# The first norm of a transformer kernel taken chunk by chunk: modulation rows in pairs, and the context's sums moved into the attention

**Profiler page.** One profiled execution on the slowest core, in us unless ns is written; L12 is line 12 of the kernel. 1 busy time (PEld: TensorE's weight loads), 2 busy tenths in 40 slices (PEclk: granted clock), 3 DMA queues, 4 the chain that ended last, 5 costly groups with the idle time before them and its releaser, 6 DMA issues.

```text
span 2031.2 us, 28103 instructions
## 1 busy us (share of the span) xinstructions
PE 1904.1 (94%) x10810; PEld 1651.1 (81%) x10810; DVE 1387.5 (68%) x2062; ACT 700.5 (34%) x963; POOL 113.9 (6%) x76
## 2 busy tenths in 40 slices
PE   1977899899999999999999999999999999889998
PEld 1956888888887888878888888888888889679998
DVE  7898899876666676677666666776665227766654
ACT  2663466422222223333322222232222214434442
POOL 2002000100000110112000001100000110010000
PEclk9978799899999999999999999999999999998999
DMA  9865754443444443433434434434433233224544
GB/s 368 310 228 106 216 212 163 156 156 130 149 148 142 153 167 132 148 135 114 147 133 155 147 139 157 165 127 155 143 136 123 86 113 137 94 94 142 177 167 156
DMA packets 75752, 316.02 MB, mean 156 GB/s; under 512 B 19060, under 2 KB 22904, under 8 KB 56344
## 3 DMA queue, kind: packets, MB, share of 16 engines
q1 hardware_dynamic: 75136, 314.15, 44.2%
q10 hardware_dynamic: 536, 0.79, 0.1%
HBM read 313.86 MB, written 1.06 MB: 155 GB/s over the span
## 4 chain that ended last, share of the span: by engine, by line
PE 80%; DVE 13%; ACT 3%; issue 3%; POOL 1%; DMA 1%; SPq 0%; DVEq 0%; ACTq 0%; POOLq 0%
PE acc L1629 76%; DVE Wl L981 2%; PE psN L1629 2%; DVE tmp L967 1%; ACT Wh L573 1%; DVE psGT L1016 1%; DMA afirst<-in_ada_w 1%; DVE XT L967 1%; DVE Hl L967 1%; DVE psGT L1019 1%; DVE Wl L1047 1%; DVE psGT L1022 1%; POOL tmp L499 1%; PE psGT L1629 0%; DVE small L1223 0%
## 5 line engine op out<-in xcount | busy, mean ns | idle before, releaser
L1629 PE MATMUL acc<-Hh,Wh 128*128 128x256 f32 (+1 forms) x2464 | 831.6, 337 | 28.7 <-DVE Hl L967 18.9
L1629 PE MATMUL acc<-Hl,Wh 128*128 128x256 f32 (+1 forms) x2464 | 821.7, 333 | 0.0
L1629 PE MATMUL acc<-Hh,Wl 128*128 128x256 f32 (+1 forms) x2464 | 821.4, 333 | 0.0
L981 DVE TENSOR_TENSOR Wl<-raw,Wh 128x2048 fp32r<-128x2048 f32 (+1 forms) x207 | 433.4, 2094 | 232.7 <-ACT Wh L573 232.3
L1629 PEld LDWEIGHTS acc<-Hh,Wh 128*128 128x128 f32 x2464 | 473.7, 192 | 85.8 <-issue 20.7
L1629 PEld LDWEIGHTS acc<-Hl,Wh 128*128 128x128 f32 x2464 | 473.9, 192 | 44.7 <-issue 0.7
L1629 PEld LDWEIGHTS acc<-Hh,Wl 128*128 128x128 f32 x2464 | 473.7, 192 | 43.9
L573 ACT ACTIVATE Wh<-raw 128x2048 fp32r<-128x2048 f32 (+1 forms) x207 | 361.0, 1744 | 323.1 <-PE acc L1629 306.6
L1629 PE MATMUL acc<-hidh,Wh 128*128 128x512 f32 (+1 forms) x770 | 270.2, 351 | 0.9 <-DVE Wl L981 0.9
L1629 PE MATMUL acc<-hidl,Wh 128*128 128x512 f32 (+1 forms) x770 | 269.2, 350 | 0.0
L1629 PE MATMUL acc<-hidh,Wl 128*128 128x512 f32 (+1 forms) x770 | 269.2, 350 | 0.0
(11 more groups left out here) (241 smaller groups left out, 1256.0 us busy)
## 6 DMA issues: line engine op xcount, KB each, us to landing
raw<-in_ffn_up SPq DMA_DIRECT2D x88, 1024.0 KB, 4.9
graw<-in_mod_w SPq DMA_DIRECT2D x144, 512.0 KB, 5.6
raw<-in_ffn_down SPq DMA_DIRECT2D x64, 704.0 KB, 4.0
graw<-in_ada_w SPq DMA_DIRECT2D x32, 512.0 KB, 6.0
raw<-in_odd_in SPq DMA_DIRECT2D x16, 1024.0 KB, 4.9
raw<-in_even_in SPq DMA_DIRECT2D x12, 1024.0 KB, 7.3
raw<-in_conv_in SPq DMA_DIRECT2D x12, 1024.0 KB, 4.9
afirst<-in_ada_w SPq DMA_DIRECT2D x8, 1024.0 KB, 13.1
```

What stands on the lines that cost most here:

```text
L981: nc.vector.tensor_tensor(Wl[:, half, 0:f], raw[:, slot, 0:f], Wh[:, half, 0:f].bitcast(f32), ALU.subtract)\
L1629: return nc.tensor.matmul(out, lhsT, rhs, start=start, stop=stop)
```

**Timings so far.**

| | us |
|---|---|
| median of 3 runs | 2028.62 |
| lowest, highest | 2027.99, 2035.21 |
| the profiled execution | 2032.98 |
| its span (first to last instruction) | 2031.2 |

**Task.**

```python
c_act = silu(c)
for l in range(2):                                   # l = 0 even, l = 1 odd
    mod = c_act @ ada_w[l] + ada_b[l]                # 3 * 1024 values
    shift, scale, gate = split(mod, 3)
    h = rms_norm(x, norm_g[l]) * (1 + scale) + shift # over the 1024 channels of a token
    y = even_mixer(h, ...) if l == 0 else odd_mixer(h, ...)
    x = x + gate * y
```

**Patch.**

- The eight loads of first rows bring chunk i together with chunk i+8 (shift and scale of the same channels) instead of chunks 2i and 2i+1. In SP's list `ident` moves behind `XT`, the first two weight tiles move ahead: tile 0 before the fifth pair of rows, tile 1 before the sixth.
- Each pair of rows is followed at once by its bias and by `(1 + scale) * norm_g` for that chunk (`pair_ready`).
- The squares of `x` are two instructions of four chunks into `xr`; PE sums all eight chunks; POOL's additions are gone from this norm. One instruction multiplies the whole of `x` by the spread reciprocal root (`n_t`); ACT applies scale and shift per chunk into `y0` and copies it to `Hh`, DVE subtracts to get `Hl`.
- DVE's order is: pairs 0, 1, 2, the mean, pair 3, the multiplication, split of tile 0, pair 4, four lows, split of tile 1, pair 5, low 4, pair 6, low 5, pair 7, lows 6 and 7.
- PE takes chunks 0 to 3 for tile 0, then for tile 1, then chunks 4 to 7 for both tiles as they come.
- The context's squares are two ACT instructions beside attention units 3 and 5, its sums 8 matmuls each behind units 5 and 7, its mean and its power stand with those of the attention's output. The norm of odd_in squares and adds 256 columns and takes one power.
- The second modulation round of even_out moves from its tile to the place of the first.

```diff
-                sp.dma_start(afirst[i][:, :, :], A["ada_w"][2 * i:2 * i + 2, :, :].rearrange("n p k -> p n k")).then_inc(a_loaded[i], 16)
+                sp.dma_start(afirst[i][:, :, :], A["ada_w"][i:i + KC + 1:KC, :, :].rearrange("n p k -> p n k")).then_inc(a_loaded[i], 16)
 ...
-            sp.dma_start(ident[:, :], A["ident"]).then_inc(ld_ident, 16)
             load_first(1)
             sp.dma_start(XT[:, :, 0:LAT], A["x_t"]).then_inc(ld_x, 16)
+            sp.dma_start(ident[:, :], A["ident"]).then_inc(ld_ident, 16)
             load_first(2)
             load_first(3)
+            load(0)
             load_first(4)
-            load(0)
+            load(1)
             load_first(5)
             load_first(6)
             load_first(7)
-            load(1)
 ...
-                if name == "odd_in":
-                    power(rctx[:, :], means[:, 2:4], 2).then_inc(n_pow, 1)
 ...
             power(rstd[:, 0:8], means[:, 0:8], 8).then_inc(ot_rstd, 1)
+            power(rctx[:, :], means[:, 16:18], 2).then_inc(n_pow, 1)
 ...
# ACT, the start
-            for k in range(KC):
-                square("even_in", k)
-            split(0)
-            norm("even_in")
+            for h in range(2):
+                nc.scalar.activation(xr[:, 4 * h:4 * h + 4, :], XT[:, 4 * h:4 * h + 4, 0:LAT], ACT.Square).then_inc(n_sq, 4)
+            split(0)
+            act.wait_ge(n_t, KC)
+            for k in range(KC):
+                if k == 3:
+                    split(1, early=True)
+                act.wait_ge(pair_ready, k + 1)
+                if k >= 4:
+                    act.wait_ge(h_ready, H0["even_in"] + k - 3)
+                nc.scalar.activation(y0[:, k % 4, :], xr[:, k, :], ACT.Identity, scale=ada[:, 0, KC + k:KC + k + 1], bias=ada[:, 0, k:k + 1])\
+                    .then_inc(y_ready, 1)
+                act.wait_ge(y_ready, k + 1)
+                nc.scalar.activation(Hh[:, k, 0:LAT], y0[:, k % 4, :], ACT.Copy).then_inc(n_hi, 1)
# ACT, beside the attention
+                if u in (3, 5):
+                    h = u // 2 - 1
+                    act.wait_ge(ld_ctx, 16)
+                    act.wait_ge(lru_xc, 4)
+                    nc.scalar.activation(ev[:, 8 + 8 * h:12 + 8 * h, :], XT[:, 4 * h:4 * h + 4, LAT:TOK], ACT.Square).then_inc(ctx_sq, 1)
# DVE, residual
-                    if s.name != "even_out" or t > 0:
+                    if s.name != "even_out" or t > 1:
                         modulation_of(s, t, u, i)
# DVE, the start
+            pair_of_rows(0)
+            pair_of_rows(1)
+            pair_of_rows(2)
+            dve.wait_ge(n_ss, 1)
+            nc.vector.tensor_scalar(means[:, 0:2], psN[:, 0:2], 1.0 / D, EPS, ALU.mult, ALU.add).then_inc(n_mean, 1)
+            pair_of_rows(3)
+            dve.wait_ge(n_spread, 1)
+            nc.vector.tensor_tensor(xr, XT[:, :, 0:LAT], psN[:, 0:LAT].rearrange("p (a n) -> p a n", a=1).to_broadcast([P, KC, LAT]), ALU.mult)\
+                .then_inc(n_t, KC)
+            split(0)
+            pair_of_rows(4)
+            for k in range(4):
+                first_low(k)
+            split(1, early=True)
+            pair_of_rows(5)
+            first_low(4)
+            pair_of_rows(6)
+            first_low(5)
+            pair_of_rows(7)
+            first_low(6)
+            first_low(7)
# DVE, behind the attention
+            dve.wait_ge(ctx_ss, 2)
+            nc.vector.tensor_scalar(means[:, 16:18], psG[:, 0:2], 1.0 / D, EPS, ALU.mult, ALU.add)
             dve.wait_ge(ot_ss, 4)
             nc.vector.tensor_scalar(means[:, 0:8], psN[:, LAT:LAT + 8], 1.0 / P, EPS, ALU.mult, ALU.add).then_inc(ot_mean, 1)
             modulation_of(S["even_out"], 0, 0, 0, ejunk)
+            modulation_of(S["even_out"], 1, 1, 0, ejunk)
# PE, in the attention
+            def context_sums(h):
+                pe.wait_ge(ctx_sq, h + 1)
+                for c in range(4):
+                    for b in range(2):
+                        ins = nc.tensor.matmul(psG[:, b:b + 1], ev[:, 8 + 8 * h + c, b * P:(b + 1) * P], ones[:, 0:1],
+                                               start=(h == c == b == 0), stop=(h == 1 and c == 3), skip_group_check=True)
+                ins.then_inc(ctx_ss, 1)
 ...
                     turn(a, u)
+                    if a is diff and u in (5, 7):
+                        context_sums(u // 2 - 2)
# PE, the start
+            for k in range(KC):
+                if k % 4 == 0:
+                    pe.wait_ge(n_sq, k + 4)
+                ins = sum_of("even_in", xr[:, k, :], k == 0, k == KC - 1)
+            ins.then_inc(n_ss, 1)
 ...
+            pe.wait_ge(lo_ready, s.n0 + 1)
+            for k in range(4):
+                pe.wait_ge(h_ready, H0["even_in"] + k + 1)
+                chunk(0, k)
+            pe.wait_ge(lo_ready, s.n0 + 2)
+            for k in range(4):
+                chunk(1, k)
+            for k in range(4, KC):
+                pe.wait_ge(h_ready, H0["even_in"] + k + 1)
+                for t in range(2):
+                    last = chunk(t, k)
+                    if k == KC - 1:
+                        last.then_inc(tile_done, 1)
```

More of the change, by code:

```diff
@@ L166, in build @@
         otsq = xc
+        y0 = OT
+        xr = tmp[:, :, :].rearrange("p a (b n) -> p (a b) n", b=2)
         ejunk = view("ejunk", 24 * KB, [P, D])
@@ L218, in build @@
         c_tanh = sem("c_tanh")
+        ctx_sq, ctx_ss = sem("ctx_sq"), sem("ctx_ss")
+        pair_ready, y_ready = sem("pair_ready"), sem("y_ready")
         b_half, sp_done, lru_sq, lru_u, lru_sg, lru_h = (sem(x) for x in ("b_half", "sp_done", "lru_sq", "lru_u", "lru_sg", "lru_h"))
@@ L272, in build @@
         NORMS = {n: i for i, n in enumerate(["even_in", "odd_in", "ffn0_up", "conv_in", "ffn1_up", "ffn2_up", "gqa_kv", "ffn3_up"])}
-        SUMMED = {"even_in": 6, "odd_in": 3, "ffn0_up": 3, "conv_in": 6, "ffn1_up": 5, "ffn2_up": 6, "gqa_kv": 6, "ffn3_up": 3}
+        SUMMED = {"even_in": 0, "odd_in": 3, "ffn0_up": 3, "conv_in": 6, "ffn1_up": 5, "ffn2_up": 6, "gqa_kv": 6, "ffn3_up": 3}
         SUM0 = {n: sum(SUMMED[m] for m in NORMS if NORMS[m] < NORMS[n]) for n in NORMS}
-        SQ_TOK = {n: LAT if n in ("even_in", "ffn3_up") else TOK for n in NORMS}
+        SQ_TOK = {n: LAT if n in ("even_in", "odd_in", "ffn3_up") else TOK for n in NORMS}
         H_ORDER = ["even_in", "even_out", "odd_in", "odd_out", "ffn0_up", "conv_in", "conv_out", "ffn1_up", "ffn2_up",
@@ L601, in square @@
                 i, c = NORMS[name], slice(0, SQ_TOK[name])
-                if name == "odd_in" and k == 0:
-                    act.wait_ge(ld_ctx, 16)
                 if k >= 6 and SUMMED[name] == 3:
@@ L1305, in _, with pair_of_rows @@
             link(stt(cfirst[:, :], ctanh[:, :], 1.0, cfirst[:, :], ALU.add, ALU.mult))
-            for i in range(KC):
+            def pair_of_rows(i):
                 dve.wait_ge(a_loaded[i], 16)
-                if i == KC - 1:
-                    split(0)
                 if i >= 2:
@@ L1318, in _, with first_low @@
                     dve.wait_ge(ld_vec, 16)
-                take_modulation(2 * i, 2, i, True)
-            ada_out(0)
-            norm("even_in")
+                dve.wait_ge(g_done, 2 * i + 2)
+                nc.vector.tensor_tensor(ada[:, 0, i:i + KC + 1:KC], gres[i % 2][:, 0:2], vec[:, COL["ada_b"] + i:COL["ada_b"] + i + KC + 1:KC],
+                                        ALU.add).then_inc(g_taken, 1)
+                dve.wait_ge(g_taken, i + 1)
+                sc = ada[:, 0, KC + i:KC + i + 1]
+                stt(sc, sc, 1.0, V("norm_g", i), ALU.add, ALU.mult).then_inc(pair_ready, 1)
+            def first_low(k):
+                dve.wait_ge(n_hi, k + 1)
+                nc.vector.tensor_tensor(Hl[:, k, 0:LAT], y0[:, k % 4, :], Hh[:, k, 0:LAT].bitcast(f32), ALU.subtract).then_inc(h_ready, 1)
+            pair_of_rows(0)
[19 more added lines that the diff above has]
+            first_low(7)
             def final_scale():
@@ L1879, in _, with chunk @@
             pe.wait_ge(ld_ident, 16)
-            norm("even_in")
-            s = S["even_in"]
-            for t in range(s.tiles):
+            for k in range(KC):
[3 more added lines that the diff above has]
+            ins.then_inc(n_ss, 1)
+            pe.wait_ge(n_rstd, 1)
+            for b in range(QB):
+                ins = spread(psN[:, b * P:(b + 1) * P], rstd, b)
+            ins.then_inc(n_spread, 1)
+            s = S["even_in"]
+            def chunk(t, k):
+                for j in range(2):
+                    last = three(acc[t][j][:, 0:LAT], (s.n0 + t) % SPLIT, j * KC + k, Hh[:, k, 0:LAT], Hl[:, k, 0:LAT], k == 0, k == KC - 1)
+                return last
+            pe.wait_ge(lo_ready, s.n0 + 1)
[11 more added lines that the diff above has]
+                        last.then_inc(tile_done, 1)
+            for t in range(2, s.tiles):
                 pe.wait_ge(lo_ready, s.n0 + t + 1)
@@ L1895, in _ @@
                 for k in range(KC):
-                    if t == 0:
```

(1 more changed line is left out.)

**Estimate beforehand.** DVE, beside a full DMA queue, bounds the start until 37.6 us, and DVE the attention. Terms +6.1+3.7-5.8=+4.0 put the profiled run at 2037.0 and the median at 2032.6 us, range 2022 to 2038.5.

**Outcome.** Run time stayed within half a per cent, up by 0.24%.

| | before | after |
|---|---|---|
| median of 11 runs, us | 2028.62 | 2035.82 |
| lowest, highest | 2027.99, 2035.46 | 2034.04, 2037.67 |
| the profiled execution, its span | 2032.98, 2031.2 | 2034.32, 2032.5 |

The ratio after to before is 1.0024, with an interval of 1.0013 to 1.0034: a quarter of a per cent slower, no change by the bound of the prediction, with the sign that its sum had. The forecast was 2032.6, inside a range of 2022 to 2038.5.

What follows compares the result with a forecast made beforehand.

Steps and rivals of the forecast that it cites:

- The start: Up to even_in's tile 2: its weight load waits behind a later sixteenth dot, costing +6.1 us (bounds +1, +8.3).
- The flight: At the start, from lamb's issue to landing of even_in's third weight tile, raw(2): taken as 10.0 us.
- Sums at 0.23 a record: PE's one-column sum matmuls: 32 records at the start take 7.4 us, 16 in the attention 3.7.
- the rival with the quicker clock: Short flight: raw(2) takes 7.0 us, a faster PE clock cuts the last context sums to 1.9; total -0.8, 2027.8; chance 0.20.
- Behind turn 7: Even attention's end: 8 context-sum matmuls ahead of the last mix, on the path, +3.7 us (bounds 1.9, 4.0).
- The second modulation: even_out's second modulation, moved into DVE's 2.91 us idle time before the spread, just fits: 0 to +0.5 us.
- even_out: Without the second modulation at its old place, tile 3 follows tile 2 directly; even_out ends 5.3 us earlier.
- The norm: odd_in's norm without the context: sums save 1.8 us, power 0.69, -2.5 in all.
- the sign that I gave: Expected in the changed kernel's norm of odd_in: one power of 2.7 us.
- The cap: odd_in's tile 1 lands at 207.0 in a full queue, leaving -5.8 of 7.8 us (bounds -5.0, -7.8).
- the slower rival: Mask-load queue starts with even_out's input and caps the second half: only -0.8 remains, total +9.0, 2037.6; chance 0.18.
- Sum: Whole kernel: start +6.1, context sums +3.7, capped second half -5.8, together +4.0 us.

Runs made afterwards that it cites:

- Experiment 3: Changed kernel with even_in's third and fourth weight tiles and two modulation rows loaded ahead of SP's wait for the sixteenth dot; ratio 0.9990.
- experiment 4: Changed kernel with even_in's third weight tile issued ahead of lruw and t5in, still behind SP's wait for the sixteenth dot; ratio 1.0011.
- experiment 5: Changed kernel with the context squares two units earlier and the context sums behind turns 3 and 5 instead of 5 and 7; ratio 1.0012.
- Experiment 2: Kernel before with the context sums, earlier second modulation of even_out and shorter norm of odd_in, but the old start; ratio 1.0002.
- experiment 1: Kernel before with the new start alone, all else as it was; ratio to before 1.0038.
- 6: Changed kernel with the load of odd_in's tile 1 ahead of the second group of mask loads, which goes out with the third; ratio 1.0020.
- 8: Kernel before with one edit: DVE's split of odd_in's tile 1 ahead of the means of odd_in's norm; ratio 0.9997.
- experiment 12: Kernel of 11 with the start's second split later on ACT (behind the fourth chunk's copy) and DVE (behind the sixth row pair); 2022.12 us, ratio 0.9946.
- 10: Changed kernel: even_in weight tiles ahead of SP's wait, context sums behind turns 3 and 5, odd_in tiles 1 and 2 ahead of masks, masks later; 2023.26 us, ratio 0.9937.
- 11: Kernel of 10 with the fourth row pair and first split in DVE's wait for the sums, tile 0's last chunks ahead of tile 1's; 2023.18 us, ratio 0.9945.

**Why the prediction was right, step by step.**

- **The start, +6.1: 6.2 at the last turn.** The sixteenth dot was put at 47.1 and came at 45.8, above all because the power took 1.58, beside a dot of 1.23, and not 2.69. The flight was put at 10.0 and took 10.2, tile 2's start at 61.2 and came at 60.3, and its length at 7.1, where it took 7.7. That the sum came out to 0.1 is in part luck: tile 2 started 0.9 earlier than put and took 0.6 longer, and the lag grew by 0.3 more up to the last turn. Experiment 3 shows that SP's wait is the cause, experiment 4 that lruw's megabyte is a quarter of the flight. Without the new second half the start cost 7.4, within the upper bound of 8.3.
- **Sums at 0.23 a record: right.** 32 took 6.96 and 16 took 3.41, though PE had been summing without a gap from 15.75; the rival with the quicker clock is out. **Behind turn 7, +3.7: 3.4**, and nothing behind turn 5; experiment 5 gives 3.3 back.
- **The second modulation, 0 to +0.5:** it fits; 0.7 was lost beside it to PE's slow clock, in the spread and the matmuls ahead of it, which I had not counted. Experiment 2 loses nothing there.
- **even_out, -5.3: -4.9** (the last residual lags 5.4 after 10.4), and -5.2 in experiment 2.
- **The norm, -2.5: -4.9.** The sums gave 2.3 instead of 1.8. The power was mis-sized: I took 2.68 as the price of POOL's first power, and 2.66 of the two powers went, since the split that had caused it now stood waiting for its tile; the sign that I gave, one power of 2.7, did not come. The error is hidden: the cap took what the norm gained. The Trainium skill has this rule ("SBUF — State Buffer", Who interferes with whom): a DVE instruction with two SBUF inputs and a GpSimd instruction that reads SBUF exclude each other, and the later one waits. For POOL the traces agree: in odd_in's norm the power behind the means takes 2.68 when a split starts just ahead of it (the kernel before, experiment 1) and 0.7 without one (after, and experiments 2, 6 and 8). For DVE they do not: in experiment 12 the split starts 0.14 behind the power and keeps its 2.29, and in the kernel after the dot at 182.89 starts inside a power and keeps its 1.23. The measurement decides: here only POOL waited.
- **The cap, -5.8 left of 7.8: -4.4 left of 9.9.** This is the term that failed. I let tile 1 land at 207.0, counted from even_out's input; it landed at 208.3. The bound that I gave for 207.8 (-5.0) was nearly it. The condition of the slower rival was met, but its price was wrong: the landing cost 1.4, not 5, and by that same bound a landing at 207.8 leaves -5.0, so the rival's -0.8 never followed from its condition. What the forecast missed and that rival named is that the queue's work starts with even_out's input: SP's first mask load starts when OT is ready, and tile 1 lands 30.2 us after OT's first scaling before, 30.7 after, 28.9 to 30.4 in experiments 2 to 5.
- **Sum, +4.0: +6.2.** Of the 2.2, 1.4 are the cap, 0.7 PE's slow clock ahead of OT, and the rest are the small differences above. The time came out 3.2 over the forecast: 2.2 are this, and for the other 1.0 (the medians lie 7.2 apart, the lag is 6.2) I can only point to the spread of the runs before.

What stays open: why the second four mask loads take SP 8.0 us in experiment 2 and 9.0 to 9.6 after and in experiments 3 to 5; how much of the 1.7 to 2.2 us that experiments 10 to 12 lose between the first scaling and 250 us is the masks' wait; and why PE's clock around the second block's first norm differs from run to run. No run here varied one of them alone.

**What to carry to other kernels.**

When work moves ahead of a semaphore that a DMA queue also waits for, price every load behind that wait: here the norm was done earlier and the tile behind it 4 us later, and four loads issued ahead of the wait gave 7 to 8 us back. A gain in front of a queue that starts with the same event is worth only what the queue's order leaves; look for the one load that the next stage needs first, and put it first. Work added to an engine with idle time is free only at the units where nothing waits behind it: the same sums cost 0 behind turn 3 and 3.4 behind turn 7.

**What the runs showed of the hardware.**

- POOL's small power takes 0.7 us alone and 2.68 when DVE's split of 2048 columns (2.28) starts just ahead of it. Where the power starts first (experiment 12), both keep the times that they have alone.
- A megabyte issued behind lamb alone took 7.2 us from its own issue to land (experiment 4), and 8.9 with lruw's megabyte just ahead of it (the kernel after). The Trainium skill's account of one DMA ("DMA: Bandwidth & Descriptors", Anatomy of one DMA), 2.0 us and then 436 GB/s, is given there for DMAs issued by GpSimd, and these are issued by SP. It makes the 2.29 MB from lamb's issue to raw(2)'s landing 7.3 us, an estimate from that page; the trace has 10.2, and the measurement decides.
- A dense run of one-column matmuls from 15.75 to 22.71 stayed at 0.22 us a record throughout, twice the 0.12 of the earlier trace rows. Filling PE's waits did not always help: in experiment 12 tile 2 starts 1.8 us earlier than in 11, and its copy on ACT comes only 0.3 us earlier (60.19 against 60.53), with the clock from 50 to 60 us at 0.83 instead of 1.00.
